# Hybrid decoder layer on 8 cores: load order of the first 1024 tokens, bias add on GpSimd, last tile in quarters, 24 products of zeros

### What is the reference?

```python
def hybrid_layer(x, conv_prev, attend_fn, w_in, conv_w, w_conv_out, w_attn_out, w_out, ln_g, ln_b):
    proj = jnp.einsum('bld,de->ble', x, w_in)              # 2048 -> 12800 columns
    gb, gc, h, z_c, q, k, v, z_a, gate_c, gate_a = jnp.split(proj, SPLIT_OFFSETS, axis=-1)
    conv_out, conv_state = short_conv(gc * h, conv_prev, conv_w)
    y_c = jax.nn.silu(z_c) * gb * conv_out
    o, k_state, v_state = attend_fn(q, k, v)               # window 128, sinks, ALiBi
    y_a = jax.nn.silu(z_a) * o
    merged = (jax.nn.sigmoid(gate_c) * jnp.einsum('blc,cd->bld', y_c, w_conv_out)
              + jax.nn.sigmoid(gate_a) * jnp.einsum('bla,ad->bld', y_a, w_attn_out))
    out = jnp.einsum('bld,de->ble', merged, w_out)
    y = layer_norm(ALPHA * x + out, ln_g, ln_b)            # mean, variance, * g + b
    return y, k_state, v_state, conv_state
```

### Which lines change?

Five things are done. The loads of the first two cuts come in another order, the second cut in quarters, with a group of four products (k and q of that cut) that goes through the quarters together; the q products of cuts 0 and 1 run ahead of their v products. The small constants, all but `qscale`, are loaded after the first v product, and the two cache copies after the eighth attention unit. The add of b moves from VectorE to GpSimd for tiles 0 to 15. The last tile is normalized, scaled and stored in four quarters by VectorE, without ScalarE's three passes. TensorE runs 24 products of zeros (128x512) before it waits for its first load.

```diff
+GROUP = [("k", 0, 1), ("k", 1, 1), ("q", 0, 1), ("q", 1, 1)]
 def work_order():
     w = [("setup",)]
-    for n in range(NCUT):
+    w += [("k", 0, 0), ("k", 1, 0), ("q", 0, 0), ("q", 1, 0), ("group",)] + GROUP
+    w += [("q", b, n) for b in range(2, 8) for n in range(2)]
+    w += [("v", t) for n in range(2) for t in TILES_OF[n]]
+    for n in range(2, NCUT):
         w += [("k", j, n) for j in range(2)]
         w += [("v", t) for t in TILES_OF[n]]
         w += [("q", b, n) for b in range(8)]
...
-    w += [("lb", prev)]
+    w += [("last", q) for q in range(4)]
...
+        zeros = SCR[:, 0:256].bitcast(BF16)
...
 def prog_pe(e):
+            e.wait_ge(v_zero, 1)
+            for i in range(24):
+                e.matmul(bank(7), lhsT=zeros[:, 0:128], rhs=zeros, start=True, stop=True)
...
+                if kind == "group":
...
+                    for quarter in range(4):
+                        e.wait_ge(d_xq[1][quarter], 16)
+                        for gi, b in zip(GROUP, gb):
+                            wv = slot(gi[1]) if gi[0] == "k" else wq[:, gi[1]]
+                            for kc in range(4 * quarter, 4 * quarter + 4):
+                                ins = e.matmul(bank(b), lhsT=wv[:, kc, :], rhs=xcut(1)[:, kc, :], start=kc == 0, stop=kc == 15)
+                            if quarter == 3:
+                                ins.then_inc(p_k if gi[0] == "k" else p_q, 1)
...
 def prog_act(e):
-            e.wait_ge(d_const, 16 * 6)
+            e.wait_ge(d_qs, 16)
...
                     e.wait_ge(a_nr, o_)
+                    if t == 16:
+                        continue
...
 def prog_dve(e):
-            e.wait_ge(d_const, 16 * 6)
+            e.memset(zeros, 0.0).then_inc(v_zero, 1)
+            e.wait_ge(d_qs, 16)
...
                     e.tensor_tensor(out=y8, in0=y8, in1=gvec, op=ALU.mult).then_inc(v_lg, 1)
-                    e.wait_ge(v_lg, o_)
-                    e.tensor_tensor(out=yt[t % 2], in0=yt[t % 2], in1=bvec, op=ALU.add).then_inc(v_lb, 1)
+                elif kind == "last":
+                    def first(q):
+                        yq = yt[0][:, q * 512:(q + 1) * 512].rearrange("p (k e) -> p k e", k=2)
+                        e.scalar_tensor_tensor(out=yq, in0=pre(16, q).rearrange("p (k e) -> p k e", k=2), scalar=nmean[:, 16:17],
+                                               in1=gvec[:, 2 * q:2 * q + 2, :], op0=ALU.add, op1=ALU.mult).then_inc(v_l1, 1)
+                    q = it[1]
+                    if q == 0:
+                        e.wait_ge(v_nm, 17)
+                        e.wait_ge(d_y[0], 16 * 8)
+                        first(0)
+                    if q < 3:
+                        first(q + 1)
+                    e.wait_ge(a_rs, 17)
+                    e.wait_ge(v_l1, q + 1)
+                    yq = yt[0][:, q * 512:(q + 1) * 512]
+                    e.scalar_tensor_tensor(out=yq, in0=yq, scalar=rs[:, 16:17], in1=bvec[:, q * 512:(q + 1) * 512], op0=ALU.mult,
+                                           op1=ALU.add).then_inc(v_l2, 1)
...
 def prog_pool(e):
-            e.dma_start(out=XT[:, 0:2048], in_=xt_d[:, 0:2048]).then_inc(d_x[0], 16)
+            x_quarter(0, 0)
             ring_load(0)
             for q in range(1, 4):
-                e.dma_start(out=XT[:, 2048 * q:2048 * (q + 1)], in_=xt_d[:, 2048 * q:2048 * (q + 1)]).then_inc(d_x[NCUT - 1 + q], 16)
-            for i in range(1, 4):
-                ring_load(i)
-            for b_ in range(8):
-                e.dma_start(out=YC[:, b_ * 2048:(b_ + 1) * 2048], in_=w_d[4 + b_]).then_inc(d_q[b_], 16)
-            for n in range(1, NCUT):
+                x_quarter(0, q)
+            ring_load(1)
+            q_load(0)
+            q_load(1)
+            for q in range(4):
+                x_quarter(1, q)
+            for b_ in range(2, 8):
+                q_load(b_)
+            ring_load(2)
+            ring_load(3)
+            for n in range(2, NCUT):
...
+            e.wait_ge(d_gb, 32)
+            for t in range(16):
+                e.wait_ge(v_lg, t + 1)
+                e.tensor_tensor(out=yt[t % 2], in0=yt[t % 2], in1=bvec, op=ALU.add).then_inc(g_lb, 1)
...
 def prog_sp(e):
-            for dst, src in (... six constants ...):
+            e.dma_start(out=qscale[:], in_=qs_d[:, :]).then_inc(d_qs, 16)
+            e.wait_ge(p_v, 1)
+            for dst, src in (... the other five ...):
                 e.dma_start(out=dst, in_=src).then_inc(d_const, 16)
-            e.dma_start(out=ks_d[:, :, :], in_=ck_d[:, DS:WIN, :]).then_inc(d_keep, 16)
-            e.dma_start(out=vs_d[:, :, :], in_=cv_d[:, DS:WIN, :]).then_inc(d_keep, 16)
...
+            e.wait_ge(a_pv, 8)
+            e.dma_start(out=ks_d[:, :, :], in_=ck_d[:, DS:WIN, :]).then_inc(d_keep, 16)
+            e.dma_start(out=vs_d[:, :, :], in_=cv_d[:, DS:WIN, :]).then_inc(d_keep, 16)
...
+            for q in range(4):
+                e.wait_ge(v_l2, q + 1)
+                e.dma_start(out=y_d[2048:2176, q * 512:(q + 1) * 512], in_=yt[0][:, q * 512:(q + 1) * 512]).then_inc(d_y[0], 16)
```

More of the change, by code:

```diff
@@ L218, in slot @@
             return RING[:, i % NRING, :].rearrange("p (k j) -> p k j", k=16)
-        d_const = sem("d_const"); d_id = sem("d_id")
-        d_x = [sem("d_x%d" % i) for i in range(NCUT + 3)]
+        d_qs = sem("d_qs"); d_const = sem("d_const"); d_id = sem("d_id")
+        d_xq = [[sem("d_xq%d_%d" % (n, q)) for q in range(4)] for n in range(2)]
+        d_x = {n: sem("d_x%d" % n) for n in range(2, NCUT)}
         d_q = [sem("d_q%d" % i) for i in range(8)]
@@ L234, in build_nc @@
         a_k = sem("a_k"); a_v = sem("a_v"); a_q = sem("a_q"); v_q = sem("v_q"); v_ko = sem("v_ko"); v_vo = sem("v_vo")
-        v_neg = sem("v_neg"); v_qs = sem("v_qs")
+        v_zero = sem("v_zero"); v_neg = sem("v_neg"); v_qs = sem("v_qs")
         v_sk = sem("v_sk"); v_t = sem("v_t"); a_e = sem("a_e"); v_rd = sem("v_rd"); v_n = sem("v_n"); a_pt = sem("a_pt"); a_pv = sem("a_pv")
@@ L242, in build_nc @@
         v_ag = sem("v_ag"); v_nm = sem("v_nm"); a_ln = sem("a_ln"); a_rs = sem("a_rs"); a_nr = sem("a_nr"); a_la = sem("a_la")
-        v_lg = sem("v_lg"); v_lb = sem("v_lb")
+        v_lg = sem("v_lg"); g_lb = sem("g_lb"); v_l1 = sem("v_l1"); v_l2 = sem("v_l2")
         RINGLOADS = [(0, p_k, ORD[("k", 0, NCUT - 1)]), (1, p_k, ORD[("k", 1, NCUT - 1)]), (2, p_v, 17), (3, p_v, 17)]
@@ L292, in prog_pe @@
                 kind, o_ = it[0], ORD[it]
-                if kind in ("k", "q", "z"):
+                if it in GROUP:
+                    continue
+                if kind == "group":
+                    gb = []
+                    for gi in GROUP:
+                        if gi[0] == "k":
+                            gb.append(take(XB[gi], (a_k, ORD[gi])))
+                        else:
+                            k_, val = QV[gi]
+                            gb.append(take(XB[gi], ((a_q if k_ else v_q), val)))
+                    for quarter in range(4):
[6 more added lines that the diff above has]
+                                ins.then_inc(p_k if gi[0] == "k" else p_q, 1)
+                elif kind in ("k", "q", "z"):
                     b_, n = it[1:]
@@ L313, in prog_pe @@
                     for kc in range(16):
[L314 to L317, removed]
+                        if kind == "k" and n == 0 and kc % 4 == 0:
+                            e.wait_ge(d_xq[0][kc // 4], 16)
+                        elif kind == "k" and n >= 2 and kc == 0:
                             e.wait_ge(d_x[n], 16)
@@ L562, in prog_dve @@
         def prog_dve(e):
-            e.wait_ge(d_const, 16 * 6)
-            e.tensor_scalar(out=nsnk[:], in0=nsnk[:], scalar1=-1.0, scalar2=None, op0=ALU.mult).then_inc(v_neg, 1)
-            e.tensor_scalar(out=nsnks[:], in0=nsnks[:], scalar1=-1.0, scalar2=None, op0=ALU.mult).then_inc(v_neg, 1)
+            e.memset(zeros, 0.0).then_inc(v_zero, 1)
+            e.wait_ge(d_qs, 16)
             for it in WORK:
@@ L594, in prog_dve @@
                     k, lo = UN[u] % 2, unit_lo(u)
-                    e.wait_ge(v_neg, 2)
-                    e.wait_ge(d_id, 48)
+                    if o_ == 1:
+                        e.wait_ge(d_const, 16 * 5)
+                        e.tensor_scalar(out=nsnk[:], in0=nsnk[:], scalar1=-1.0, scalar2=None, op0=ALU.mult).then_inc(v_neg, 1)
+                        e.tensor_scalar(out=nsnks[:], in0=nsnks[:], scalar1=-1.0, scalar2=None, op0=ALU.mult).then_inc(v_neg, 1)
+                        e.wait_ge(v_neg, 2)
+                        e.wait_ge(d_id, 48)
                     if o_ > 2:
@@ L729, in ring_load, with x_quarter, q_load @@
                 e.dma_start(out=RING[:, i % NRING, :], in_=src_ap).then_inc(d_w[i % NRING], 16)
-            e.dma_start(out=XT[:, 0:2048], in_=xt_d[:, 0:2048]).then_inc(d_x[0], 16)
+            def x_quarter(n, q):
+                lo = 16 * CUTS[n][0] + 2048 * q
```

(32 more changed lines are left out.)

### What does the profiler show before the change?

One profiled execution on the slowest core, in us unless ns is written; L12 is line 12 of the kernel. 1 busy time (PEld: TensorE's weight loads), 2 busy tenths in 40 slices (PEclk: granted clock), 3 DMA queues, 4 the chain that ended last, 5 costly groups with the idle time before them and its releaser, 6 DMA issues.

```text
span 1898.8 us, 29599 instructions; the slowest of 8 cores (1891.8 to 1898.8 us)
## 1 busy us (share of the span) xinstructions
PE 1808.6 (95%) x10384; PEld 945.9 (50%) x10384; DVE 751.0 (40%) x1864; ACT 451.4 (24%) x1127; POOL 90.3 (5%) x172
## 2 busy tenths in 40 slices
PE   5599999999999999999999999999999999999894
PEld 2245745545545545555444444455566666444341
DVE  0000157667667665344212121212222222167776
ACT  0011135545555553011111111111111111012222
POOL 3000000000000000000000000000000000000000
PEclk9799999999999999999999999999999999999997
DMA  9980053212112022222345444547444443756533
GB/s 157 159 144 1 13 89 46 30 18 46 21 26 46 13 35 45 37 45 34 56 68 87 78 67 79 89 67 110 69 67 67 67 67 56 142 149 208 166 115 110
DMA packets 40557, 141.77 MB, mean 75 GB/s; under 512 B 5792, under 2 KB 9376, under 8 KB 37152
## 3 DMA queue, kind: packets, MB, share of 16 engines
q0 software_dynamic: 27008, 97.36, 32.1%
q1 hardware_dynamic: 13408, 42.51, 7.8%
HBM read 218.72 MB, written 22.42 MB: 127 GB/s over the span
## 4 chain that ended last, share of the span: by engine, by line
PE 77%; DVE 7%; issue 6%; ACT 5%; DMA 3%; another core or an unknown queue 1%; DVEq 0%; POOL 0%; ACTq 0%; SPq 0%; POOLq 0%
PE ps L424 25%; PE ps L413 20%; PE ps L319 14%; PE ps L432 12%; DVE RING L717 2%; DMA QA<-x 2%; PE ps L329 2%; PE ps L452 2%; DMA RING<-w 1%; ACT SCR L483 1%; ACT RING L557 1%; ACT RING L559 1%; PE ps L373 1%; DVE XT L703 1%
## 5 line engine op out<-in xcount | busy, mean ns | idle before, releaser
L413 PE MATMUL ps<-XT,RING 128*128 128x512 bf16 (+2 forms) x2560 | 494.2, 347 | 0.0
L424 PE MATMUL ps<-XT,RING 128*128 128x512 bf16 (+2 forms) x2560 | 483.7, 347 | 0.0
L424 PEld LDWEIGHTS ps<-XT,RING 128*128 128x128 bf16 x2560 | 250.5, 98 | 220.1
L413 PEld LDWEIGHTS ps<-XT,RING 128*128 128x128 bf16 x2560 | 241.8, 98 | 208.9 <-issue 11.9
L687 DVE SCALAR_TENSOR_TENSOR SCR<-SCR,ps 128x512 f32<-128x512 f32 (+2 forms) x80 | 48.6, 607 | 481.8 <-PE ps L432 481.8
L319 PE MATMUL ps<-XT,RING 128*128 128x512 bf16 (+2 forms) x800 | 157.1, 359 | 25.3 <-DMA RING<-w 15.7
L483 ACT ACTIVATE SCR<-SCR,nm 128x257 f32<-128x257 f32 (+1 forms) x272 | 133.5, 493 | 168.8 <-DVE nm L607 158.4
L541 ACT ACTIVATE SCR<-ps 128x512 f32<-128x512 f32 (+2 forms) x80 | 42.7, 533 | 426.1 <-PE ps L424 426.1
L319 PE MATMUL ps<-XT,YC 128*128 128x512 bf16 (+2 forms) x640 | 121.2, 352 | 20.6 <-DMA YC<-w 20.6
L729 POOL DMA_DIRECT2D RING<-w x140 | 74.5, 539 | 1267.5 <-PE ps L413 544.5
L432 PE MATMUL ps<-YC,RING 128*128 128x512 bf16 (+2 forms) x640 | 130.7, 347 | 0.0
(11 more groups left out here) (116 smaller groups left out, 1323.6 us busy)
## 6 DMA issues: line engine op xcount, KB each, us to landing
RING<-w POOLq DMA_DIRECT2D x140, 512.0 KB, 6.0
y<-RING SPq DMA_DIRECT2D x17, 1024.0 KB, 4.7
XT<-x SPq DMA_DIRECT2D x17, 512.0 KB, 5.2
YC<-x SPq DMA_DIRECT2D x17, 256.0 KB, 6.4
QA<-x SPq DMA_DIRECT2D x17, 256.0 KB, 6.9
YC<-w POOLq DMA_DIRECT2D x8, 512.0 KB, 64.6
XT<-xt POOLq DMA_DIRECT2D x2, 2048.0 KB, 91.8
XT<-wo POOLq DMA_DIRECT2D x2, 2048.0 KB, 27.6
```

What stands on the lines that cost most here:

```text
L413: ins = e.matmul(bank(b)[:, 0:w], lhsT=slot(i)[:, kc, :], rhs=xcut(n)[:, kc, :], start=kc == 0, stop=kc == 15)
L424: ins = e.matmul(bank(b)[:, 0:w], lhsT=slot(i)[:, kc, :], rhs=xcut(n)[:, kc, :], start=kc == 0, stop=kc == 15)
```

### How fast was the old version?

| | us |
|---|---|
| time, median of 3 runs | 1924.1 |
| the 3 runs | 1924.77, 1924.1, 1897.63 |
| time of the profiled execution | 1900.37 |
| its span (slowest core, core 4) | 1898.8 |
| spans of the 8 cores | 1891.8 to 1898.8 |
| TensorE busy | 1808.6 (95%) |
| VectorE busy | 751.0 (40%) |
| ScalarE busy | 451.4 (24%) |
| GpSimd busy | 90.3 (5%) |
| mean granted TensorE clock | 0.984 |

### Faster or slower?

| | before | after |
|---|---|---|
| time, median of the runs | 1924.43 | 1844.38 |
| lowest and highest run | 1897.63, 1933.77 | 1841.81, 1845.14 |
| profiled execution: its time | 1900.37 | 1843.8 |
| profiled execution: span | 1898.8 | 1842.2 |
| TensorE busy | 1808.6 (95%) | 1806.6 (98%) |

The account below looks back on a forecast made before the run. TensorE, busy 95% of the span, was taken as the bound, with only its two ends to win: 31 + 8 + 15 = 54 us off the profiled 1900.4, near 1846, set at 1850 us for upward scatter; range 1836 to 1876.

Parts of the forecast that it names:

- The front: At the start: removed load waits of 20.6 and 4.3 us, slow products behind them, and a quieter first load give 31 us.
- The three gaps between the quarters of x: At the start: TensorE's three waits of about 1.4 us each between the quarters of x should mostly stay.
- The zeros: At the start: products of zeros buy little, since the gaps between the quarters of x come after them.
- Waits of TensorE in the last stage: Last stage: TensorE's wait of 2.95 us for VectorE plus 1.8 us slow, and once more likewise, go: 8 us.
- The lag at the end: Kernel end: last residual add, 12 us behind TensorE, should lose this lag without VectorE's 2.29 us bias add per tile.
- The last tile in quarters: Kernel end: the last tile in quarters, with no ScalarE passes, gives some 3 us more.
- The copies in the convolution stage: Convolution stage: the moved cache copies find DMA engines two tenths busy and weights loaded ahead.
- The way to a slower time: Last stage: sixteen GpSimd adds of 16 us would pace it, 256 instead of 216 us, about 1935 us; slower: 0.03.
- scatter upward: Whole kernel: runs scatter upward, so the forecast was set at 1850 us instead of near 1846.

### Why was the prediction right?

The main cause of the gain, shown: the two cache copies no longer take the DMA engines while TensorE waits for weights and x at the start. Moved behind the attention units in the old kernel and with nothing else changed, they take 25.4 us off (1897.94 to 1872.55 us). Put back at the front of the new kernel they cost 20.5 us (1844.38 to 1864.89). The second cause, as large, is the add of b on VectorE, which kept VectorE behind TensorE through the last stage: put back there, it costs 20.8 us (1865.16 us).

- **The front, forecast 31 us, measured 31.6 us.** The prediction let the wait of 20.6 us for a q block and that of 4.3 us for the second cut of x go, with some 2.5 us of slow products behind each. Both went, and the slow products behind them had cost 2.5 and 2.3 us. The three gaps between the quarters of x stayed, as said, but are longer (2.37, 1.63 and 1.28 us, where they had been 1.36, 1.35 and 1.40). The prediction named two reasons together, the late copies and the new order. With the copies alone moved late the third cut of x starts, by the median of the eight cores, at 113.4 instead of 138.4 us (24.9 us), and at 107.5 us with the rest of the front (6.0 us: the new order of the loads, the group of four products and the late constants, which were not tried one by one). The first product came at 12.6 instead of 14.5 us, 1.9 us, where 1 us had been forecast.
- **The zeros, forecast to buy little.** The kernel without them took 1842.28 us against 1844.38. With them the first four products take 1.02 instead of 1.87 us, and then TensorE waits 2.4 us for the next quarter of x; the four products behind that wait take 1.86 us again. On two of the eight cores, where TensorE waited 3.4 and 3.6 us after the zeros, already the first four take 1.86 us. So the gaps, and no missing head start, keep the start slow.
- **Waits of TensorE in the last stage, forecast 8 us, measured 8.7 us.** Two waits of 2.95 and 2.06 us on VectorE, each with a slow product behind it (sixteen matmuls in 5.30 instead of 3.62 us), are gone. The prediction gave the first wait as 2.95 us and 1.8 us of slowness and the second as likewise, which is 9.5 us and not 8; the two waits with the slowness behind them had cost 8.4 us.
- **The lag at the end, forecast 12 us, measured 12.3 us.** Before, the last residual add started at 1883.99 us, with TensorE done at 1871.64; after, at 1831.81 with TensorE done at 1831.70. The reason given was that VectorE without the 2.29 us add needs some 11 us per tile against TensorE's 13.8. It needs 10.8 us, and in each of the last tiles it is idle, waiting for a product. That reason is right but half of the story: with the add VectorE took 13.2 us per tile there, also less than 13.8. The lag arose before, on tiles 0 to 7, where TensorE had only half of the products left to do (6.9 us per tile against VectorE's 10.45), and 0.6 us per tile was too little to make it up. With only the add on VectorE again the lag is back, 13.8 us, though the last tile still goes in quarters.
- **The last tile in quarters, forecast 3 us, measured 4.4 us.** From the last residual add to the end it is 10.4 us instead of 14.8. With the last tile whole the kernel took 1848.79 us. In us this is the term that was mis-sized most: the three ScalarE passes (0.81, 0.80 and 1.22 us) and the two whole-tile passes of VectorE (2.29 us each) are replaced by eight of 0.75 us, and the store of the first quarter starts while the rest is computed.
- **The copies in the convolution stage, forecast free.** There they land in 17.1 and 24.5 us, and TensorE waits for no load in that stage, on any core.
- **The way to a slower time** was an add on GpSimd of 16 us, which would pace the last stage. It takes 4.53 us, and GpSimd waited 9.30 us ahead of its last one. The price named for it, 256 us instead of 216 and so about 1935 us, does not add up: 40 us on top of the 1869 us that the front leaves are 1909 us. Nothing measured hangs on it. The Trainium skill (GPSIMD Engine Reference, Elementwise — side-by-side cycle accounting) gives 4497 ns for this add of 2048 columns and 2293 ns on VectorE; the trace agrees with both, 4.53 and 2.29 us.

The sum of the terms was 54 us and came out as 56.6 us. The time forecast, 1850 us, was 5.6 us high: 2.6 us from the terms (1.4 the quarters, 0.7 the waits of the last stage, 0.6 the front, 0.3 the lag, less 0.4 lost on the way), 3.6 us from what was added for scatter upward, less the 0.6 us by which the median lies above the profiled execution. The scatter upward did not come (all executions of the new kernel lie between 1841.81 and 1845.14 us).

### What carries over to other kernels?

A bulk copy that nothing waits for belongs behind the loads that the first products wait for, in time and not only in another queue: here 3.8 MB cost 20 to 25 us at the start and nothing visible in the stage where the DMA engines were 2 to 3 tenths busy. Look at how far an engine that evacuates PSUM is behind TensorE at the last product, and in which stretch it fell behind: its pace in the last tiles does not tell. A small pass per tile moved to an idle engine pays twice, once as waits of TensorE and once as the whole lag at the end. Before heating TensorE ahead of the first load, look whether the first real products have gaps between them.

### What did the runs show of the hardware?

- **Copies on one queue can hold the loads of the other almost entirely.** With the copies issued at 1.5 and 2.3 us, the first weight block, issued at about 2.2 us on the other queue, was usable at 35.1 us instead of 12.6. In the old kernel the copies were issued behind six small constants, at 4.57 and 11.92 us; the first weight block came at 14.5 us there and the hole was at 48 to 68 us. The place of the hole moved with the order of issue, its cost hardly did: by the median of the eight cores the third cut starts 24.0 us later with the copies early in the new kernel, and 24.9 us later in the old one. The landings fit a queue that works off its transfers in order: in the old kernel the last constant (`csall`, 128 KB), ahead of the copies, landed at 42.8 us, the copies at 56.0 and 68.0 us, and TensorE's hole began at 48 us. This is read from one trace; no run moved the constants alone.
- **The granted clock of a profile can miss a slow stretch.** The same stretch in the windows view (its length, busy time of PE, PEld, DVE, ACT and POOL, then PEclk, DMA share, GB/s), first of the kernel without the zeros:

```profile
12.00:26.00 14.00, 7.54 (x17) 1.84 (x18) 0.00 (x0) 1.23 (x1) 5.58 (x11) 1.00 1.03 158
```

  and of the kernel after:

```profile
12.00:26.00 14.00, 6.62 (x16) 1.62 (x16) 0.00 (x0) 1.39 (x2) 5.58 (x11) 0.60 1.03 160
```

  From 16 us on both kernels run four products of 512 columns in 1.86 to 1.87 us there. Without the zeros the weight loads between them start 0.43 us apart (16.31 and 16.74 us), and 512 columns in 0.43 us is the lower level, 1.2 GHz; yet one shows a granted clock of 1.00 and the other 0.60. So the means, 0.998 without zeros and 0.993 with, say nothing of the start: the durations of the products do. The Trainium skill (TensorE: Matmul & The Clock Gate, Seeing it yourself) warns that the trace events of the clock gate on trn2 were "observed to be unreliable"; the trace agrees, with 1.00 beside 0.60 for the same pace.
- **GpSimd's add did not slow VectorE's residual adds.** While the 4.53 us add ran, they took 0.68 to 0.69 us, against 0.67 to 0.69 us in the kernel before.
